# Six reorderings of work in a kernel of four mixers

### What is the reference?

```python
def sqrelu_mlp(h, w1, w2):
    return jnp.square(jax.nn.relu(h @ w1)) @ w2

# first block, per layer (1024 wide, 512 tokens and, in layer 0, 256 context tokens)
        x_lat = x_lat + m_lat[:, 2] * rms_norm(y_lat, norm_g[i, 1])
        h = modulate(rms_norm(x_lat, norm_g[i, 2]), m_lat[:, 3], m_lat[:, 4])
        x_lat = x_lat + m_lat[:, 5] * rms_norm(sqrelu_mlp(h, mlp_w1[i], mlp_w2[i]), norm_g[i, 3])

# end of the GLA mixer
    def out(o, h):
        y = rms_norm(o, g_o).astype(h.dtype).reshape(B, -1, GLA_HEADS * GLA_DV)
        return (y * jax.nn.silu(h @ w_r)) @ w_o

# second block, per layer: mixers[0] is the gated DeltaNet, mixers[1] retention
        y = mixers[i % N_MIXERS_2](x * (1.0 + sc1) + sh1)
        x = layer_norm(DN_ALPHA * x + (1.0 + g1) * y, ln_g[i, 0], ln_b[i, 0])
        y = conv_ffn(x * (1.0 + sc2) + sh2, ffn_up[i], ffn_conv_w[i], ffn_conv_b[i], ffn_down[i])
        x = layer_norm(DN_ALPHA * x + (1.0 + g2) * y, ln_g[i, 1], ln_b[i, 1])

def conv_ffn(h, w_up, conv_w, conv_b, w_down):
    gate, up = jnp.split(h @ w_up, 2, axis=-1)
    gate = causal_dwconv(gate, conv_w) + conv_b
    return (jax.nn.silu(gate) * up) @ w_down
```

### Which lines change?

- DeltaNet's first weights: both halves of the first weight group of the gated DeltaNet are split on ScalarE before the last square of the second perceptron's output, and on VectorE before the last addition, and no longer after the norm's deviation.
- Feed-forward lows: in the first feed-forward part the third group of down weights is split after four of the eight last pieces of modulation, and no longer after all eight; within a pair the second group of up weights is split ahead of the pieces.
- Perceptron quarters without turns: only the first quarter lets units 0 and 1 take turns over the input blocks; TensorE's loop over four quarters becomes one quarter in straight code and a loop over three, in which unit 0 is followed by unit 1.
- Additions first: in the second perceptron VectorE adds a unit of the output before it splits the next weights.
- Retention outputs: unit 8 starts with the score tiles of unit 6, and waits for those of unit 7 only before its second half of tiles.
- Last gated squares: in GLA's last head ScalarE squares unit 13 in PSUM, and the copy to `g_o` follows the square.

```diff
--- before.py
+++ after.py
@@ -1228,19 +1228,21 @@
                     spans = [(h, HALF, slice(h * HALF, (h + 1) * HALF)) for h in range(2)]
                 else:
                     spans = [(0, n, slice(0, n))]
-                with pe.Fori(0, 4) as it:
-                    w = split_group(S, it, 0, DB, 256)
+                def opening():
+                    w = split_group(S, 0, 0, DB, 256)
                     for v in range(2):
-                        claim(pe, S, it, v)
+                        claim(pe, S, 0, v)
                     for v, k in turns(DB):
                         if v == 0:
                             input_split(k, 2 * DB * i)
                             if k == DB // 2:
-                                second_half(S, it, 0)
+                                second_half(S, 0, 0)
                         last = split_product(unit(S, v), w, v * P, k, x_parts(n, k), k == 0, k == DB - 1)
                         if k == DB - 1:
                             last.then_inc(acc_ready, 1)
-                    for u in range(2, 16):
+
+                def quarter(it, first):
+                    for u in range(first, 16):
                         if u % 2 == 0:
                             w = split_group(S, it, u // 2, DB, 256)
                         claim(pe, S, it, u)
@@ -1254,6 +1256,11 @@
                         last.then_inc(acc_ready, 1)
                         if u in MOD_SUM_AFTER:
                             mod_sum(i, it, MOD_SUM_AFTER[u], 2 - i)
+
+                opening()
+                quarter(0, 2)
+                with pe.Fori(1, 4) as it:
+                    quarter(it, 0)
 
             square_sum("h0m", T)
             pe.wait_ge(mod_ready, 2)
@@ -1706,14 +1713,16 @@
                                              r_rot[:, 0, b, t:SEQ], start=b == 0, stop=b == 1)
                     last.then_inc(acc_ready, 1)
                 emptied(pe, S, it, 6)
-                emptied(pe, S, it, 7)
                 for j in range(2):
                     claim(pe, S, it, 8 + j)
-                    for i in range(2):
-                        m = (2 * j + i) * P
-                        for t in range(LT):
-                            last = pe.matmul(unit(S, 8 + j)[:, i, t * P:SEQ], r_v[:, t, m // CTX, m % CTX:m % CTX + P],
-                                             r_s[:, t, 0:SEQ - t * P], start=t == 0, stop=t == LT - 1)
+                    for pair in range(2):
+                        if j == 0 and pair == 1:
+                            emptied(pe, S, it, 7)
+                        for i in range(2):
+                            m = (2 * j + i) * P
+                            for t in range(2 * pair, 2 * pair + 2):
+                                last = pe.matmul(unit(S, 8 + j)[:, i, t * P:SEQ], r_v[:, t, m // CTX, m % CTX:m % CTX + P],
+                                                 r_s[:, t, 0:SEQ - t * P], start=t == 0, stop=t == LT - 1)
                     last.then_inc(acc_ready, 1)
 
             ret_head(0, True)
@@ -2097,8 +2106,12 @@
                 else:
                     out_highs("gla_out", [g_out[:, b, :] for b in range(DB)], range(DB - 2))
                     high_weights("gla_out", 0, 0)
-                emptied(act, S, it, 13)
-                f(sq[:, :, 0:SEQ], g_o, ACT.Square).then_inc(gsq_ready, 1)
+                if final:
+                    finished(act, S, it, 13)
+                    f(sq[:, :, 0:SEQ], unit(S, 13), ACT.Square).then_inc(gsq_ready, 1)
+                else:
+                    emptied(act, S, it, 13)
+                    f(sq[:, :, 0:SEQ], g_o, ACT.Square).then_inc(gsq_ready, 1)
 
             per = 5
             gla_head(0, True, False)
@@ -2121,7 +2134,10 @@
             mlp(1, SEQ)
             act.wait_ge(ab_in, 48)
             f(w_ab_hi[:, :, :], w_ab[:, :, :], ACT.Copy).then_inc(ab_high, 1)
-            squares("y1m", lambda b: y_mlp[:, b, 0:SEQ], SEQ, lambda b: emptied(act, "mlp1", 3, 8 + b))
+            y1m_at = lambda b: y_mlp[:, b, 0:SEQ]
+            squares("y1m", y1m_at, SEQ, lambda b: emptied(act, "mlp1", 3, 8 + b), range(DB - 1))
+            high_weights("gdn_gate", 0, 0)
+            squares("y1m", y1m_at, SEQ, lambda b: emptied(act, "mlp1", 3, 8 + b), range(DB - 1, DB))
             act.wait_ge(mod_summed, 1 + 2 * MOD_CHUNKS)
             deviation("y1m", SEQ, D)
             const(tab[:, 0:1664], A["tab_gdn"], tab_in)
@@ -2132,7 +2148,6 @@
                 act.wait_ge(qk_ready, it * 2 + j + 1)
                 f(d_cp[:, j, :, 3:SEQ + 3], sc[:, j], ACT.Copy).then_inc(qk_moved, 1)
 
-            high_weights("gdn_gate", 0, 0)
             act.wait_ge(mod_ready, 4)
             modulate(2, 0, 24)
             high_weights("gdn_gate", 0, 1)
@@ -2712,10 +2727,14 @@
                     for u in range(16):
                         if 2 * u < MOD_PIECES[i]:
                             mod_piece(i, it, 2 * u, ((0, 1), (2,))[i])
-                        if u % 2 == 0 and u < 14:
-                            split_weights(S, it, u // 2 + 1)
-                        elif u == 14 and not last:
-                            split_weights(S, it + 1, 0)
+                        def next_weights():
+                            if u % 2 == 0 and u < 14:
+                                split_weights(S, it, u // 2 + 1)
+                            elif u == 14 and not last:
+                                split_weights(S, it + 1, 0)
+
+                        if i == 0 or u < 8:
+                            next_weights()
                         if u < 8:
 
                             dve.wait_ge(hid_high, it * 8 + (32 * i + u + 1))
@@ -2730,8 +2749,12 @@
                                 y = y_mlp[:, u - 8, 0:n]
                                 ins = tt(y, y, unit(S, u)[:, 0, 0:n], ADD)
                             free(ins, S, u)
+                            if i == 1:
+                                next_weights()
                             for b in {13: (1, 2, 3, 4), 14: (5, 6)}.get(u, ()) if last else ():
                                 add_square(f"y{i}m", b, n)
+                        if i == 1 and u == 14 and last:
+                            split_weights("gdn_gate", 0, 0)
                         if 2 * u < MOD_PIECES[i]:
                             mod_piece(i, it, 2 * u + 1, ((0, 1), (2,))[i])
 
@@ -2872,12 +2895,13 @@
                 else:
                     out_lows("gla_out", [g_out[:, b, :] for b in range(DB)], range(DB - 2))
                 dve.wait_ge(g_done, it * 1 + 1)
+                if final:
+                    split_weights("gla_out", 0, 0)
+                    dve.wait_ge(gsq_ready, GLA_H)
                 finished(dve, S, it, 13)
                 free(cp(g_o, unit(S, 13)), S, 13)
                 if not final:
                     split_weights(S, it + 1, 1)
-                else:
-                    split_weights("gla_out", 0, 0)
 
             dve.wait_ge(g1_ready, 1)
             cp(halves(hgate[0:GATES]), sc[0:GATES, 0, :, 0:HALF]).then_inc(g1_moved, 1)
@@ -2889,6 +2913,7 @@
                 gla_head(it, False, False)
             st.leave(GLA_H - 1)
             gla_head(GLA_H - 1, False, True)
+            emptied(dve, S, GLA_H - 1, 13)
             head_out(slice(2 * GLA_H - 2, 2 * GLA_H), GLA_H)
             out_lows("gla_out", [g_out[:, b, :] for b in range(DB)], range(DB - 2, DB))
             split_weights("gla_out", 0, 1)
@@ -2921,7 +2946,6 @@
 
             dve.wait_ge(ab_high, 1)
             tt(w_ab_lo[:, :, :], w_ab[:, :, :], w_ab_hi[:, :, :].bitcast(F32), SUB).then_inc(ab_split, 1)
-            split_weights("gdn_gate", 0, 0)
             residual("y1m", SEQ, 1, 3, y_mlp[:, :, 0:SEQ], DB * 3)
             split_weights("gdn_gate", 0, 1)
             for j in range(2):
@@ -3176,10 +3200,11 @@
 
                 stage = f"ffn{i}_down"
                 split_weights(stage, 0, 1)
-                if i == 0:
-                    for p in range(DB):
-                        mod_piece(2, MOD_CHUNKS - 1, p, (2,))
-                before = {b: [(stage, *divmod(2 * b + 2, 4))] for b in range(7)}
+                for p in range(DB if i == 0 else 0):
+                    if p == DB // 2:
+                        split_weights(stage, 0, 2)
+                    mod_piece(2, MOD_CHUNKS - 1, p, (2,))
+                before = {b: [(stage, *divmod(2 * b + 2, 4))] for b in range(1 - i, 7)}
                 after = {b: [(stage, *divmod(2 * b + 3, 4))] for b in range(7)}
                 add_residual(stage, l, 3, x0, f"ln{i}f", 2 * i + 1, before, after, 2 if i == 0 else None)
 
@@ -3191,8 +3216,8 @@
                         for p in range(p0, p0 + 4 if i == 0 else p0):
                             mod_piece(2, it, p, (2,))
 
+                    split_weights(up, it, 1)
                     pieces(0)
-                    split_weights(up, it, 1)
                     pieces(4)
                     emptied(dve, up, it, 0)
                     for tap in (2, 0, 1):
```

### What did one profiled run look like?

One profiled execution on the slowest core, in us unless ns is written; L12 is line 12 of the kernel. 1 busy time (PEld: TensorE's weight loads), 2 busy tenths in 40 slices (PEclk: granted clock), 3 DMA queues, 4 the chain that ended last, 5 costly groups with the idle time before them and its releaser, 6 DMA issues.

```text
span 3538.9 us, 46300 instructions
## 1 busy us (share of the span) xinstructions
PE 3384.7 (96%) x17662; PEld 2896.5 (82%) x17662; DVE 1960.8 (55%) x2780; ACT 1282.3 (36%) x1660; POOL 229.5 (6%) x388
## 2 busy tenths in 40 slices
PE   8999989999999999999989999899998999999998
PEld 5899979999987887787768888678877888778886
DVE  5756564544456554645466677577635333454444
ACT  4455451312324333433353444332323222433332
POOL 1101010101000000111100000122100000000000
PEclk9999999999999999999999999999999999999999
DMA  6322123323321111554421111155533222222232
GB/s 221 107 66 70 62 72 104 113 92 116 103 74 36 48 53 55 164 166 152 157 83 37 36 36 48 45 193 174 169 103 99 76 74 71 68 75 95 95 90 89
DMA packets 298161, 334.98 MB, mean 95 GB/s; under 512 B 17617, under 2 KB 266321, under 8 KB 297937
## 3 DMA queue, kind: packets, MB, share of 16 engines
q1 hardware_dynamic: 265008, 232.93, 21.0%
q0 software_dynamic: 29440, 96.49, 8.8%
q10 hardware_dynamic: 3617, 4.26, 0.4%
HBM read 331.55 MB, written 2.10 MB: 94 GB/s over the span
## 4 chain that ended last, share of the span: by engine, by line
PE 86%; DVE 7%; issue 2%; DMA 2%; ACT 2%; DVEq 0%; ACTq 0%; SPq 0%; POOLq 0%; POOL 0%
PE acc L824 66%; PE sc L824 6%; PE sc L1517 2%; DMA wring<-in_mlp_w 1%; PE sc L971 1%; PE acc L1517 1%; PE acc L1715 1%; DVE d_col L2650 1%; PE acc L1107 1%; DVE w_lo L2549 1%; DMA wring<-in_ada_w 1%; DVE xT L3149 0%; ACT arena L1939 0%; PE acc L1374 0%; PE acc L1489 0%
## 5 line engine op out<-in xcount | busy, mean ns | idle before, releaser
L824 PE MATMUL acc<-x_lo,w_hi 128*128 128x512 f32 (+1 forms) x2288 | 860.9, 376 | 1.7 <-DVE xT L3114 1.1
L1853 ACT ACTIVATE w_hi<-wring 128x1024 fp32r<-128x1024 f32 (+3 forms) x452 | 421.8, 979 | 1026.4 <-DMA wring<-in_mlp_w 485.3
L2549 DVE TENSOR_TENSOR w_lo<-wring,w_hi 128x1024 fp32r<-128x1024 f32 (+3 forms) x450 | 491.1, 1130 | 536.4 <-ACT w_hi L1853 535.6
L824 PEld LDWEIGHTS acc<-x_lo,w_hi 128*128 128x128 f32 x2288 | 433.8, 190 | 68.9 <-issue 4.1
L824 PE MATMUL acc<-hid_hi,w_hi 128*128 128x512 f32 (+1 forms) x1120 | 412.6, 368 | 7.8 <-DVE arena L2731 4.1
L824 PE MATMUL acc<-hid_hi,w_lo 128*128 128x512 f32 (+1 forms) x1120 | 408.5, 365 | 0.0
L824 PE MATMUL acc<-x_hi_holes,w_hi 128*128 128x512 f32 x768 | 306.3, 399 | 15.7 <-DVE x_lo L2701 13.9
L824 PE MATMUL acc<-x_hi_holes,w_lo 128*128 128x512 f32 x768 | 304.6, 397 | 0.0
L824 PE MATMUL acc<-hid_lo,w_hi 128*128 128x384 f32 (+1 forms) x768 | 271.3, 353 | 0.0
L824 PE MATMUL acc<-x_hi,w_hi 128*128 128x384 f32 (+2 forms) x704 | 243.3, 346 | 14.7 <-DVE x_lo L2704 6.2
L824 PE MATMUL acc<-x_hi_seq,w_hi 128*128 128x512 f32 x576 | 230.0, 399 | 17.8 <-DVE x_lo L2704 12.6
(11 more groups left out here) (465 smaller groups left out, 6129.8 us busy)
## 6 DMA issues: line engine op xcount, KB each, us to landing
wring<-in_mlp_w SPq DMA_DIRECT2D x64, 1024.0 KB, 5.5
rows_or_mod<-in_ada_w POOLq DMA_DIRECT2D x208, 256.0 KB, 3.2
wring<-in_ffn_up SPq DMA_DIRECT2D x44, 1024.0 KB, 5.1
wring<-in_ret_w_in SPq DMA_DIRECT2D x24, 1024.0 KB, 5.1
rstd<-in_ada_w POOLq DMA_DIRECT2D x88, 256.0 KB, 3.3
wring<-in_ffn_down SPq DMA_DIRECT2D x32, 704.0 KB, 4.7
wring<-in_gdn_w_in SPq DMA_DIRECT2D x16, 1024.0 KB, 5.6
tab<-in_ada_w POOLq DMA_DIRECT2D x40, 256.0 KB, 3.4
```

The lines of the kernel that those rows point to most:

```text
L824: ins = pe.matmul(o, lhsT, rhs, start=start, stop=stop)
L1853: f(w_hi[s][:, c], (wring[s] if src is None else src)[:, c], ACT.Copy).then_inc(w_high, 1)
L2549: tt(w_lo[s][:, c], (wring[s] if src is None else src)[:, c], w_hi[s][:, c].bitcast(F32), SUB).then_inc(w_split, 1)
```

### How long did it take before?

| what | before |
|---|---|
| time, median of 3 (lowest to highest) | 3547.6 us (3545.83 to 3552.74) |
| time of the profiled execution | 3540.57 us |
| its span, mean granted TensorE clock | 3538.9 us, 0.984 |
| TensorE busy | 3384.7 us, 96% |
| VectorE busy | 1960.8 us, 55% |
| ScalarE busy | 1282.3 us, 36% |
| DMA, mean | 95 GB/s |
| chain that ended last, by engine | PE 86%, DVE 7%, issue 2%, DMA 2%, ACT 2% |

### What was expected?

The prediction took TensorE, busy 96% of the span, to bound the kernel. Its gains, 3.4 + 2.4 + 4.5 + 2.7 + 1.1 = 14.1 us, were taken as 13 us: 3534.5 us, range 3527 to 3543.

### Did it help?

Change in run time: +1.5%.

| | before | changed |
|---|---|---|
| time, median (lowest to highest) | 3547.6 us (3545.83 to 3552.74) | 3596.7 us (3591.82 to 3605.57) |
| span of the profiled execution | 3538.9 us | 3603.9 us |
| mean granted TensorE clock | 0.984 | 0.972 |
| TensorE busy | 3384.7 us | 3425.4 us |
| VectorE busy | 1960.8 us | 1964.4 us |

The changed kernel is slower: ratio 1.0147 with a 95% interval of 1.0132 to 1.0163, about 49 us. The number of matmuls is the same, 17662, and still TensorE is busy 40.7 us longer. These are lines of the changed kernel's page: the granted clock in 40 slices of 90 us each, and two groups of matmuls.

What follows compares the result with a forecast made beforehand.

Steps and rivals of the forecast that it cites:

- DeltaNet's first weights: At the gated DeltaNet's entry, splitting the first weight group leaves the chain from the norm's deviation to the residual: 3.4 us gained.
- additions first: In the second perceptron, adding an output unit before splitting the next weights was said to give next to nothing by itself.
- the lows within a pair: In the first feed-forward part, splitting the second up group ahead of the modulation pieces was said to give next to nothing.
- third down group earlier: In the down product, TensorE's longest wait for low weights, 2.4 us, should go when VectorE splits the third group earlier.
- quarters without turns, additions first: At six later quarter starts of both perceptrons, TensorE's stops mostly go: 4.5 of about 6 us; additions first next to nothing.
- retention outputs: In retention, four waits for the score tiles of unit 7, 3.0 us in all, are covered by other matmuls: 2.7 us.
- last gated squares: In GLA's last head, the copy of 1.24 us leaves the chain: 1.1 us net gained.
- The rival for a slower kernel: Second perceptron: some 16 weight groups each 0.7 us late, plus straight-quarter instruction loading, give about 3556 us; chance of slower 0.04.

### Why was the prediction wrong?

The prediction was 3534.5 us (3547.6 less 13 is 3534.6) with a range of 3527 to 3543 and a chance of 0.04 of slower; the kernel took 3596.7 us, 49 us more than before.

**Main cause: the split of the second up group ahead of the modulation pieces, which the prediction put at nothing.** It said that the additions first "give next to nothing by themselves, as do the lows within a pair", and gave no reason. That is the step that failed. With the pieces ahead of the split again and all else as changed, the kernel took 3530.3 us; with this part alone added to the kernel before, it took 3623.6 us against 3548.3. VectorE is busy only 72% of the up product (166 of 231 us) and none of its work grew, yet the order of its work mattered. The split has to wait for a load that is issued only as the pair starts, when TensorE has left the ring slot, and the eight pieces, four of which had filled that wait and started the reloads of their own four buffers, were put behind it. In the pair read in full that idles VectorE 2.6 us for the weights and 6.1 us for reloads (5.7 us a pair over the stage, none before). The last piece ends 20.6 us and no longer 12.0 us after the start, and TensorE, in its own fixed order, comes to the sum over the pieces after 16.4 us.

**Two deadlines lie on VectorE's chain, and the sum in the middle of the pair is the first.** With the sum moved to the pair's end and VectorE's order as changed, the kernel took 3565.3 us: 31 us less than the 3596.7 us of the whole change, and still 35 us more than the 3530.3 us with four pieces ahead. The wait moved to the next pair's low weights, which VectorE splits after the pieces, the convolution and the silu. With two of the eight pieces ahead it took 3541.6 us. So the loss comes from a deadline missed and doesn't grow in proportion to the pieces behind the split.

**Nearly half of the loss in that stage is the clock.** Of its 71.2 us in the trace, 39.6 us are waits and 31.6 us are the same matmuls taking longer. In the pair read in full, after a stop of 4.4 us, the granted clock was 0.57 over the sum and 0.68 over the last 24 matmuls of the pair, which took 8.5 us in place of 5.8. The Trainium skill says in "TensorE: Matmul & The Clock Gate", section "Part 1: The HAM clock gate", that a hardware block sets TensorE's clock, 1.2 or 2.4 GHz, by how busy the engine has been recently; this trace agrees, with 0.57 and 0.68 after the stop of 4.4 us and 1.00 before it. In the run with two pieces ahead, where the stops are about 0.8 us each, the pair read in full was granted 1.00.

**The other terms, from the traces of the kernel before and of the changed one with the pieces ahead again:**

| part | predicted gain | measured in the trace |
|---|---|---|
| DeltaNet's first weights | 3.4 us | TensorE's wait 9.9 to 6.7, 3.2 us |
| third down group earlier | 2.4 us | longest wait for low weights 2.4 to 0.6, stage 143.8 to 141.5 us, 2.3 us |
| quarters without turns, additions first | 4.5 us + 0 | 2.9 us in the first perceptron, 7.5 in the second |
| retention outputs | 2.7 us | waits 3.0 to 0.4, 2.6 us |
| last gated squares | 1.1 us | wait 2.5 to 1.1, 1.4 us |

They make 19.9 us against 14.1 predicted, and 17.9 us between the medians (3530.3 and 3548.3 us). The mechanisms named for the forecast gain did work. The term that was too small is the additions first, which the prediction counted as nothing, with a row misread. It took three of the four waits for additions in the second perceptron to be stops at the quarters' starts. In the trace of the kernel before they end 12 us ahead of those starts, among the output units: the waits end at 1503.4, 1596.7 and 1689.7 us, the stops begin at 1515.5, 1608.8 and 1701.9. The stops themselves made 5.8 us in both perceptrons and 1.1 us afterwards, 4.7 us gained against 4.5 forecast. The waits for additions, 4.1 us, are gone too, which no term held.

One more run shows what took them away. With the quarters without turns but the weights again split before the additions, the second perceptron took 374.6 us, against 363.3 with the additions first and 370.8 before; the stops at its quarters' starts were gone, and the waits for additions were 7.4 us. So beside the new quarters the additions first are worth 11.3 us there, 7.0 us of idle time and 4.3 us of matmuls that ran longer. These are single executions. It is the feed-forward's mistake with the sign turned: an addition whose data is ready stood behind a split that waits for a load.

**The rival for a slower kernel** that the prediction named, additions that delay the splits together with loading of straight code, was wrong in both halves; its 3556 us was not worked out, for 16 groups delayed by 0.7 us are 11.2 us, less than the gain forecast. The additions help, and the other parts, straight code and all, gain. The page of the profile shows the instruction queue grown only from 62 to 90 packets of code (1.02 to 1.47 MB), from 0.1% to 0.2% of the DMA engines' span. The load that VectorE waits for was seen, in the perceptron, but there as a delay of the weights and not as a delay of what stands behind them.

One caution on single traces: by spans, before to changed is 65.0 us, by medians 49.1 us. The profiled executions lay at the low end of one kernel (3540.57 us against a median of 3547.6) and at the high end of the other (3605.57 against 3596.7). For the same reason the spans of the kernel before and of the one with the pieces ahead again differ by only 9.4 us, less than the table's sum: in the stretch of the DeltaNet heads (from 1886 to 2193 us before), whose instructions no part changes, the latter took 4.8 us longer (311.7 against 306.9).

### What carries over to other kernels?

On an engine that works in order, a step that waits for a load belongs behind the work that is ready, above all where that work starts reloads of its own: ask of each moved call not what it costs but what will stand behind it while it waits, and compare the end of that chain with the moment at which the bottleneck engine needs it. Here keeping to that gave 11.3 us (additions ahead of the split) and going against it cost 66 us (pieces behind the split). Where the bottleneck is TensorE, a repeated stop of several microseconds costs more than its length: here 39.6 us of stops brought another 31.6 us of slower matmuls, and in the run with the sum at the pair's end nine stops, 29.0 us, brought about 12.6 (243.9 us of matmuls in ten pairs against 231.3).

### What did the runs show of the hardware?

- Ten stops of 3.96 us on average, 4.4 at most, cost TensorE another 3.2 us a pair: 231.0 us of matmuls became 262.6 us over ten pairs, granted clock 0.90. In two pairs with the sum at the end the slow stretch lay differently against the stop. After 5.1 us of standing still the granted clock was 0.61 already during the stop and 0.59 over the next 3.5 us; after 2.5 us it was 0.94 during the stop and 0.54 over the next 3.4 us; the rest of both pairs up to the next stop was granted 1.00. After a stop of 0.8 us (2477.33) it stayed at 1.00, and so did, with two pieces ahead, a pair with 0.4 us of idle time.
- A reload of the same 256 KB did not always land in the same time: the one on the chain took 7.71 us in the changed kernel's pair, and between 4.20 and 7.36 us in six pairs with the sum at the end. What decides it was not tried. A loop's length read off a single pair of a stalled trace is therefore not that of the loop once the stall is moved.
